# One rounding and one low part per projection weight block in a one-core convolution, chunk-MLP and MoE layer

## The chip, the cores and the metric

The kernel runs on one core of one Trainium2 chip. The metric is the device time in microseconds; the median of three runs before is 1037.75 us (1037.23 to 1037.76).

## The reference

One decoder layer over 512 prompt tokens and 8 samples (T = 520 rows, D = 1024), all in float32. Each branch reads columns of one input projection:

```python
z = jnp.einsum('bld,de->ble', x, w_in)        # 10 roles of 1024 columns
a_bg, a_cg, a_h, b_val, b_gate, c_u, c_v, gate_pre = jnp.split(z, ...)
y_a = (a_bg * causal_dwconv(a_cg * a_h, conv_a_w)) @ w_a_out
y_b = silu(layer_norm(causal_dwconv(b_val * sigmoid(b_gate), conv_b_w) + bias)) @ w_b_out
y_c = (c_u * chunk_spatial_gate(layer_norm(c_v), ...)) @ w_c_out
m = (g_a * y_a + g_b * y_b + g_c * y_c) @ w_o          # g: sigmoids of gate_pre
h = layer_norm(ALPHA * x + m)
y = layer_norm(ALPHA * h + moe_ffn(h))                # 16 experts, grouped top 2
```

## The kernel before

**Split products.** A float32 matrix product is made of three products in TensorE's fp32r format. Each operand is written as a high part, its value rounded to fp32r, and a low part, the difference between value and high part. The product is then hi*hi + hi*lo + lo*hi. ScalarE makes the high part of the weights (`w_hi`) and GpSimd the low part (`w_lo`).

**Blocks.** The projections are 112 blocks, numbered n. A block is 1024 rows by 128 columns of a weight matrix, laid out as 128 partitions by 8 row blocks by 128 columns, so 128x1024 elements. A block costs TensorE 48 matmuls of 260 columns: 8 row blocks, 3 products, 2 halves of the 520 tokens (`project`, L1055; the first block has its own `project_first`, L1077, which runs all of one token half first). The order is: 48 blocks of the six roles of the first stage (columns j = 0 to 7, six roles each), 16 of G_A with w_a_out in turn, 8 of C_U, 16 of G_C with w_c_out, 16 of G_B with w_b_out, and 8 of W_o. After them come the router and the experts.

**Buffers and queues.** `raw`, `w_hi` and `w_lo` each have two slots; block n uses slot n mod 2. SyncE's queue loads block n into `raw` (`load`, L417) when w_lo of block n-2 is made (512 KB, 3.7 us). ScalarE runs in its written order (`next_w`, L739): rounding of block n+1, which waits for its load and for the end of TensorE's block n-1; then the evacuation of block n from PSUM (`evacuate`, L721); then the rounding of n+2, and so on. In between stand table loads, sigmoids of cb (L801) and square roots for the layer norms (`root`, L810). GpSimd follows with `lower` (L586), one difference for each half of the block's eight row blocks. The semaphore `w_split` counts two per block, starting from 4, and `w_rounded` counts two per block.

**What TensorE waits for.** `project` waits for `w_split` to reach 2n+5 ahead of row block 0 and 2n+6 ahead of row block 4, so it starts when the first half is there. W_o's blocks come from `wo`, which is held in SBUF in two parts; their rounding (`round_wo`, L774) and low part (L612 to L616) go by halves, and they use `project` too.

**VectorE beside it.** In the first stage it convolves (`branches`, L1480). While the G_A blocks run, it sums over the columns and squares for the two layer norms: `sum_blocks` (L1539) writes `acc_a` or `acc_b` last (L1546), which TensorE multiplies by a matrix of 1/D (`mean`, L1070). It then divides by the root (`whiten`, L1548), and makes high and low parts of the branches (`split`, L1580: `p_hi`, `p_lo`, `q_hi`, `q_lo`).

Of the kernel before, what the change touches and what calls it, by code (L numbers as in the profile page):

```python
# [22 lines left out]
F32 = mybir.dt.float32  # L23
# [3 lines left out]
ALU = mybir.AluOpType  # L27
ACT = mybir.ActivationFunctionType
# [4 lines left out]
KB = D // P  # L33
# [80 lines left out]
def build(nc, x_prompt, x_sample, state_conv_a, state_conv_b, w_in, conv_a_w, w_a_out, conv_b_w, conv_b_bias,  # L114
# [16 lines left out]
    with ExitStack() as ctx:  # L131
# [13 lines left out]
        def place(name, where, shape, dt=F32, plus=0):  # L145
            return nc.alloc_sbuf_tensor_at(name, shape, dt, offset=at[where] + plus)
# [8 lines left out]
        def sem(name):  # L155
            return ctx.enter_context(nc.semaphore(name))
# [14 lines left out]
        raw = place("raw", "RING", [P, 2, KB, P])  # L171
        w_hi = place("w_hi", "RING", [P, 2, KB, P], F32R, plus=2 * D * 4)
        w_lo = place("w_lo", "RING", [P, 2, KB, P], F32R, plus=4 * D * 4)
# [108 lines left out]
        w_rounded = sem("w_rounded")  # L282
        w_split = sem("w_split")
# [291 lines left out]
        def _(pool):  # L575
# [8 lines left out]
            pool.memset(eps_t[:, 0:1], EPS).then_inc(const_ready, 1)  # L584

            def lower(slot, n):  # L586
                for h in range(2):
                    k = slice(h * KB // 2, (h + 1) * KB // 2)
                    pool.wait_ge(w_rounded, n * 2 + (h + 1))
                    pool.tensor_tensor(w_lo[:, slot, k], raw[:, slot, k], w_hi[:, slot, k].bitcast(F32), ALU.subtract).then_inc(w_split, 1)  # L590

            with pool.Fori(0, N_GA // 6) as j:
                for r in range(6):
                    lower(r % 2, j * 6 + r)
# [14 lines left out]
            with pool.Fori(0, (N_WO - N_GA) // 2) as j:  # L609
                for s in range(2):  # L610
                    lower(s, j * 2 + (N_GA + s))
            for i in range(KB):  # L612
                for h in range(2):
                    k = slice(h * KB // 2, (h + 1) * KB // 2)
# [96 lines left out]
        def _(act):  # L711
            act.sem_inc(evacuated, 2)
            def round_w(slot, use, n):

                act.wait_ge(raw_in[slot], use * 16 + 16)
                act.wait_ge(proj_done, n + 1)
                for h in range(2):
                    k = slice(h * KB // 2, (h + 1) * KB // 2)
                    act.activation(w_hi[:, slot, k], raw[:, slot, k], ACT.Copy).then_inc(w_rounded, 1)  # L719

            def evacuate(n, src, out, func=ACT.Copy):  # L721
                act.wait_ge(proj_done, n + 3)
# [8 lines left out]
            for b in range(4):  # L731
                if b == 3:
                    round_w(0, 0, 0)
                act.wait_ge(x_turned, b + 2)
                act.activation(x_hi[:, :, b * P:(b + 1) * P], x_tile[b][:].rearrange("p h (k t) -> p (h k) t", t=P), ACT.Copy).then_inc(x_rounded, 1)
# [3 lines left out]
            def next_w(s, use, n):  # L739

                round_w(1 - s, use if s == 0 else use + 1, n + 1)
# [271 lines left out]
        def _(pe):  # L1013
# [41 lines left out]
            def project(slot, n, hi, lo, wait_free=True, ready=None):  # L1055

                if wait_free:
                    pe.wait_ge(evacuated, n + 1)
                for k in range(KB):
                    if k % (KB // 2) == 0:  # L1060
                        pe.wait_ge(w_split, n * 2 + (5 + k // (KB // 2)))
                    if ready is not None:
                        pe.wait_ge(ready, k + 1)
                    for w, x in ((w_hi, hi), (w_hi, lo), (w_lo, hi)):
                        for h in range(2):
                            mm = pe.matmul(pr[slot][:, h, 0:HALF], w[:, slot, k, :], x[:, k, h * HALF:(h + 1) * HALF],  # L1066
                                           start=(k == 0 and w is w_hi and x is hi), stop=(k == KB - 1 and w is w_lo))
                mm.then_inc(proj_done, 1)
# [8 lines left out]
            def project_first():  # L1077

                for h in range(2):
                    pe.wait_ge(x_split, 4 + h)  # L1080
                    for k in range(KB):
                        if h == 0 and k % (KB // 2) == 0:
                            pe.wait_ge(w_split, 5 + k // (KB // 2))
                        for w, x in ((w_hi, x_hi), (w_hi, x_lo), (w_lo, x_hi)):
                            mm = pe.matmul(pr[0][:, h, 0:HALF], w[:, 0, k, :], x[:, k, h * HALF:(h + 1) * HALF],
                                           start=(k == 0 and w is w_hi and x is x_hi), stop=(k == KB - 1 and w is w_lo))
                mm.then_inc(proj_done, 1)

            project_first()
            for r in range(1, 6):  # L1090
                project(r % 2, r, x_hi, x_lo)
                if r == 1:
                    setup_rows()
            with pe.Fori(1, KB) as j:
                for r in range(6):
                    project(r % 2, j * 6 + r, x_hi, x_lo)

            def pairs(n0, count, hi, lo, ready):
                with pe.Fori(0, count) as o:
                    project(0, o * 2 + n0, x_hi, x_lo)  # L1100
                    pe.wait_ge(ready, KB)
                    project(1, o * 2 + (n0 + 1), hi, lo)
# [33 lines left out]
            for name, src in (("tailB", tail_b[:]), ("tailA", tail_a[:]), ("tailV", v[:, :, TP:T])):  # L1136
                work_wait(pe, name)
                k = src.shape[2]
# [43 lines left out]
            for b in range(NTB):  # L1182
                n = P if b < 4 else TS
# [12 lines left out]
            for b in range(NTB):  # L1196
                n = P if b < 4 else TS
# [884 lines left out]
```

## Time and profile before

| What | Value |
|---|---|
| Span of the profiled execution | 1037.2 us |
| Timed runs, median | 1037.75 us |
| TensorE matmuls busy | 1007.7 us (97%) |
| VectorE busy | 795.6 us (77%) |
| ScalarE busy | 481.2 us (46%) |
| GpSimd busy | 379.7 us (37%) |
| Chain of waits, by engine | PE 58%, issue 25%, POOL 13%, DVE 3% |
| w_lo differences (L590), 208 | 298.3 us busy, 1455 ns mean |
| w_hi roundings (L719), 208 | 118.9 us busy, 622 ns mean |

The page gives no time of the profiled execution apart from its span; the timed runs lie within 0.6 us of it. In the profile PE is TensorE, DVE VectorE, ACT ScalarE and POOL GpSimd. The busy share of an engine tells how full it is, and the chain of waits tells whose end released the next step, followed back from the last instruction. A row of the timeline gives the start, the length, the engine, the line of the kernel, what is written from what, and how many instructions are merged in the row. In brackets stands how long the engine was idle before it and what ended this.

### The profile page before, as it was taken

What the parts mean: (1) busy time and instruction counts of PE and PEld (TensorE: products, weight loads), DVE (VectorE), ACT (ScalarE), POOL (GpSimd) and SP (SyncE); (2) the same over time, 40 slices, a digit from 0 to 9 for tenths busy, and PEclk for the clock granted to TensorE, in tenths of its full rate; (3) what the DMA queues carried; (4) which work ended last, traced back from release to release, by engine and by line L of the source; (5) the groups of instructions that cost most, each with busy time, mean ns of one, the idle gap of its engine ahead of it and who ended that gap; (6) DMA issues with size and microseconds to landing.
All of it is one profiled execution on the core that took longest, in us unless ns stands there. A gap on an engine that the chain in (4) does not pass through costs nothing.

```text
span 1037.2 us, 19765 instructions
## 1 busy us (share of the span) xinstructions
PE 1007.7 (97%) x7303; PEld 910.3 (88%) x7303; DVE 795.6 (77%) x977; ACT 481.2 (46%) x676; POOL 379.7 (37%) x278
## 2 busy tenths in 40 slices
PE   7999999999999999999999999998999999999995
PEld 7999999999999898999999999986677777777773
DVE  2698889888989996663344488336989898998987
ACT  4232323232322244244442323342888787878865
POOL 3444444444454771445454544420210000000355
PEclk9999999999999999999999999998999999999998
DMA  7433333333333222233324631727999999999475
GB/s 219 126 94 92 90 90 92 91 91 89 93 90 93 82 66 56 70 121 100 101 81 126 203 107 49 307 103 289 401 383 399 389 399 390 401 391 400 163 242 180
DMA packets 147291, 190.54 MB, mean 184 GB/s; under 512 B 6820, under 2 KB 114340, under 8 KB 147229
## 3 DMA queue, kind: packets, MB, share of 16 engines
q1 hardware_dynamic: 140107, 176.74, 48.9%
q0 software_dynamic: 3008, 10.55, 3.2%
q10 hardware_dynamic: 4129, 2.67, 1.0%
q8 instruction: 25, 0.41, 0.2%
q14 instruction: 22, 0.17, 0.1%
HBM read 179.16 MB, written 11.76 MB: 184 GB/s over the span
## 4 chain that ended last, share of the span: by engine, by line
PE 58%; issue 25%; POOL 13%; DVE 3%; ACT 1%; DMA 0%; POOLq 0%; DVEq 0%; ACTq 0%
PE pr L1066 28%; PE pr L1259 16%; POOL w_lo L590 12%; PE work L1259 8%; PE work L1235 1%; PE work L1149 1%; PE pr L1300 1%; PE pr L1279 1%; DMA hs<-h_rows,ids 0%; PE work L1176 0%; PE work L1125 0%; DVE y_a L1996 0%; PE pr L1224 0%; PE pr L1168 0%; DVE work L1987 0%
## 5 line engine op out<-in xcount | busy, mean ns | idle before, releaser
L590 POOL TENSOR_TENSOR w_lo<-raw,w_hi 128x512 fp32r<-128x512 f32 x208 | 298.3, 1455 | 334.9 <-ACT w_hi L719 334.9
L1066 PE MATMUL pr<-x_hi,w_hi 128*128 128x260 f32 x1264 | 254.9, 283 | 0.2 <-POOL w_lo L590 0.2
L1066 PE MATMUL pr<-x_hi,w_lo 128*128 128x260 f32 x1264 | 254.8, 283 | 0.0
L1066 PE MATMUL pr<-x_lo,w_hi 128*128 128x260 f32 x1264 | 254.3, 283 | 0.0
L723 ACT ACTIVATE ev<-pr 128x520 f32<-128x520 f32 x96 | 58.2, 606 | 377.6 <-PE pr L1066 377.6
L1066 PEld LDWEIGHTS pr<-x_hi,w_hi 128*128 128x128 f32 x1264 | 194.9, 188 | 0.5 <-POOL w_lo L590 0.4
L1066 PEld LDWEIGHTS pr<-x_hi,w_lo 128*128 128x128 f32 x1264 | 194.9, 188 | 0.0
L1066 PEld LDWEIGHTS pr<-x_lo,w_hi 128*128 128x128 f32 x1264 | 194.3, 188 | 0.0
L1508 DVE SCALAR_TENSOR_TENSOR work<-b_pad,par,work 128x512 f32<-128x512 f32 x224 | 148.2, 743 | 0.0
L719 ACT ACTIVATE w_hi<-raw 128x512 fp32r<-128x512 f32 x208 | 118.9, 622 | 4.5 <-issue 2.2
L627 POOL DMA_INDIRECT hs<-h_rows,ids x15 | 19.3, 1287 | 247.5 <-DVE ids L1782 247.5
L1259 PE MATMUL pr<-ring,hs_hi 128*96 128x512 f32 x246 | 97.7, 397 | 0.0
L1259 PE MATMUL pr<-ring,hs_lo 128*96 128x512 f32 x246 | 96.7, 393 | 0.0
L1686 DVE TENSOR_TENSOR w_up_lo<-w_up,ring 128x1024 fp32r<-128x1024 f32 x64 | 75.2, 1219 | 18.8 <-ACT ring L855 18.7
L855 ACT ACTIVATE ring<-w_gate 128x1024 fp32r<-128x1024 f32 x64 | 67.8, 1062 | 24.1 <-PE pr L1259 10.6
L1686 DVE TENSOR_TENSOR w_down_lo<-w_down,ring 128x1024 fp32r<-128x1024 f32 x64 | 75.4, 1216 | 1.7 <-ACT ring L855 1.7
L1686 DVE TENSOR_TENSOR w_gate_lo<-w_gate,ring 128x1024 fp32r<-128x1024 f32 x64 | 75.4, 1215 | 0.8 <-ACT ring L855 0.7
L1568 DVE TENSOR_TENSOR ev<-ev,ev 128x520 f32<-128x520 f32 x16 | 11.9, 743 | 79.9 <-ACT ev L723 79.9
L855 ACT ACTIVATE ring<-w_down 128x1024 fp32r<-128x1024 f32 x64 | 65.6, 1053 | 4.6 <-PE pr L1259 4.0
L855 ACT ACTIVATE ring<-w_up 128x1024 fp32r<-128x1024 f32 x64 | 62.4, 1046 | 2.1 <-PE pr L1251 1.8
L1259 PEld LDWEIGHTS pr<-ring,hs_lo 128*96 128x96 f32 x246 | 39.7, 161 | 17.2
L1259 PEld LDWEIGHTS pr<-ring,hs_hi 128*96 128x96 f32 x246 | 39.7, 162 | 15.9
(395 smaller groups left out, 1771.2 us busy)
## 6 DMA issues: line engine op xcount, KB each, us to landing
raw<-in_w_in_dram SPq DMA_DIRECT2D x80, 512.0 KB, 3.7
w_gate<-in_expert_w_gate_dram SPq DMA_DIRECT2D x16, 2048.0 KB, 14.1
w_up<-in_expert_w_up_dram SPq DMA_DIRECT2D x16, 2048.0 KB, 12.7
w_down<-in_expert_w_down_dram SPq DMA_DIRECT2D x16, 2048.0 KB
y_rows<-y_out SPq DMA_DIRECT2D x14, 384.0 KB
raw<-in_w_a_out_dram SPq DMA_DIRECT2D x8, 512.0 KB, 3.6
raw<-in_w_c_out_dram SPq DMA_DIRECT2D x8, 512.0 KB, 3.7
raw<-in_w_b_out_dram SPq DMA_DIRECT2D x8, 512.0 KB, 3.7
```

Of the source, the lines that this page charges most:

```text
L590: pool.tensor_tensor(w_lo[:, slot, k], raw[:, slot, k], w_hi[:, slot, k].bitcast(F32), ALU.subtract).then_inc(w_split, 1)
L627: pool.indirect_dma_start(out=hs[:], out_offset=None, in_=h_rows, in_offset=bass.IndirectOffsetOnAxis(ap=ids[:, m % 2:m % 2 + 1], axis=0)) ...
L719: act.activation(w_hi[:, slot, k], raw[:, slot, k], ACT.Copy).then_inc(w_rounded, 1)
L723: act.activation(out, src[:, :, 0:HALF], func).then_inc(evacuated, 1)
L855: act.activation(rounded(kind, i, last, opening, slots), chunk(kind, s, i), ACT.Copy).then_inc(ps.hi[kind], 1)
L1066: mm = pe.matmul(pr[slot][:, h, 0:HALF], w[:, slot, k, :], x[:, k, h * HALF:(h + 1) * HALF], start=(k == 0 and w is w_hi and x is hi), sto ...
L1149: mm = pe.matmul(work[TILE[f"sp{q}"]][:, i, c * P:(c + 1) * P], vt[:, c, g * P:(g + 1) * P], ws_t[:, g, :], start=True, stop=True)
L1235: mm = pe.transpose(work[0][:, k // 4, k % 4 * C:(k % 4 + 1) * C], source[:, (k % 2 * 4 + k // 2) * P:(k % 2 * 4 + k // 2 + 1) * P], ident ...
L1259: mm = pe.matmul(out(h), x[:, k, :], w[:, cols], start=(k == 0 and x is hi and w is w_hi_i), stop=(k == k_of * CH - 1 and x is lo))
L1508: do(dve.scalar_tensor_tensor(acc, b_pad[:, k:k + TP], col(j, R_CONVB + k), acc, ALU.mult, ALU.add))
L1568: do(dve.tensor_tensor(gate[:], gate[:], prod[:], ALU.mult))
L1686: dve.tensor_tensor(chunk(kind, s, i, w_e_lo), chunk(kind, s, i), rounded(kind, i, last, opening, slots).bitcast(F32), ALU.subtract).then_ ...
```

## The change

Each block loaded into `raw` is rounded by one ScalarE operation of 128x1024 and its low part is made by one GpSimd operation of 128x1024; before it was two of 128x512 on each engine. Both now add 2 to their semaphore at the end. TensorE waits once per block, ahead of row block 0, for the whole. W_o's blocks keep their halves on ScalarE and GpSimd, but TensorE waits for both at the start of the block there too, because they use the same `project`.

```diff
             def lower(slot, n):
-                for h in range(2):
-                    k = slice(h * KB // 2, (h + 1) * KB // 2)
-                    pool.wait_ge(w_rounded, n * 2 + (h + 1))
-                    pool.tensor_tensor(w_lo[:, slot, k], raw[:, slot, k], w_hi[:, slot, k].bitcast(F32), ALU.subtract).then_inc(w_split, 1)
+                pool.wait_ge(w_rounded, n * 2 + 2)
+                pool.tensor_tensor(w_lo[:, slot], raw[:, slot], w_hi[:, slot].bitcast(F32), ALU.subtract).then_inc(w_split, 2)
...
                 act.wait_ge(proj_done, n + 1)
-                for h in range(2):
-                    k = slice(h * KB // 2, (h + 1) * KB // 2)
-                    act.activation(w_hi[:, slot, k], raw[:, slot, k], ACT.Copy).then_inc(w_rounded, 1)
+                act.activation(w_hi[:, slot], raw[:, slot], ACT.Copy).then_inc(w_rounded, 2)
...
                 for k in range(KB):
-                    if k % (KB // 2) == 0:
-                        pe.wait_ge(w_split, n * 2 + (5 + k // (KB // 2)))
+                    if k == 0:
+                        pe.wait_ge(w_split, n * 2 + 6)
...
                     for k in range(KB):
-                        if h == 0 and k % (KB // 2) == 0:
-                            pe.wait_ge(w_split, 5 + k // (KB // 2))
+                        if h == 0 and k == 0:
+                            pe.wait_ge(w_split, 6)
```

## Rows read from the trace of the kernel before

**Rows 1.** The page: busy us, share of the span and instructions; shares of the chain by line

```profile
PE 1007.7 (97%) x7303; PEld 910.3 (88%) x7303; DVE 795.6 (77%) x977; ACT 481.2 (46%) x676; POOL 379.7 (37%) x278
...
PE pr L1066 28%; PE pr L1259 16%; POOL w_lo L590 12%; PE work L1259 8%; PE work L1235 1%; PE work L1149 1%; PE pr L1300 1%; PE pr L1279 1%; DMA hs<-h_rows,ids 0%; PE work L1176 0%; PE work L1125 0%; DVE y_a L1996 0%; PE pr L1224 0%; PE pr L1168 0%; DVE work L1987 0%
```

**Rows 2.** The timeline (start us, us, engine, line, tiles, count), one usual block

```profile
316.69 0.61 ACT L723 ACTIVATE ev<-pr 128x520 f32<-128x520 f32 x1 [4.12 <-PE pr L1066]
...
317.19 1.14 ACT L719 ACTIVATE w_hi<-raw 128x512 fp32r<-128x512 f32 x2
...
322.45 0.60 ACT L723 ACTIVATE ev<-pr 128x520 f32<-128x520 f32 x1 [4.12 <-PE pr L1066]
...
317.89 2.54 POOL L590 TENSOR_TENSOR w_lo<-raw,w_hi 128x512 fp32r<-128x512 f32 x2 [3.23 <-ACT w_hi L719]
...
322.26 0.40 PE L1066 MATMUL pr<-p_hi,w_hi 128*128 128x260 f32 x2
```

**Rows 3.** The timeline, the first block

```profile
11.03 1.25 PE L1030 MATMUL pr<-ident 128*128 128x128 f32 x10
...
11.88 1.15 ACT L719 ACTIVATE w_hi<-raw 128x512 fp32r<-128x512 f32 x2 [0.59 <-DMA raw<-in_w_in_dram]
...
12.60 5.02 POOL L590 TENSOR_TENSOR w_lo<-raw,w_hi 128x512 fp32r<-128x512 f32 x4 [10.76 <-ACT w_hi L719]
...
14.01 0.36 PE L1085 MATMUL pr<-x_hi,w_hi 128*128 128x260 f32 x1 [1.72 <-POOL w_lo L590]
```

**Rows 4.** The timeline, DVE, POOL and PE, 321 to 357 us

```profile
321.02 2.33 DVE L1542 TENSOR_TENSOR sq<-v 128x2080 f32<-128x2080 f32 x1
...
339.72 3.30 DVE L1542 TENSOR_TENSOR sq<-sq 128x2080 f32<-128x2080 f32 x1
...
354.45 1.74 DVE L1546 TENSOR_TENSOR acc_b<-sq 128x520 f32<-128x520 f32 x1
...
336.92 11.20 POOL L590 TENSOR_TENSOR w_lo<-raw,w_hi 128x512 fp32r<-128x512 f32 x4 [4.95 <-ACT w_hi L719]
...
356.24 1.15 PE L1074 MATMUL work<-acc_b,mean_w 128*128 128x260 f32 x4 [2.24 <-DVE acc_b L1546]
```

**Rows 5.** The timeline, ACT, PE and DVE, 372 to 383 us

```profile
372.87 1.15 ACT L719 ACTIVATE w_hi<-raw 128x512 fp32r<-128x512 f32 x2
...
374.99 0.51 PE L1066 MATMUL pr<-p_hi,w_hi 128*128 128x260 f32 x2 [0.33 <-POOL w_lo L590]
...
377.34 5.53 DVE L1554 TENSOR_TENSOR v<-v,std 128x4160 f32<-128x4160 f32 x1
```

**Rows 6.** The timeline, ACT and DVE, 485 to 489 us

```profile
485.23 1.16 ACT L719 ACTIVATE w_hi<-raw 128x512 fp32r<-128x512 f32 x2
...
488.56 0.61 ACT L723 ACTIVATE ev<-pr 128x520 f32<-128x520 f32 x1 [0.87 <-PE pr L1066]
...
486.27 1.59 DVE L1584 TENSOR_TENSOR p_lo<-cb,p_hi  x1
```

**Rows 7.** The timeline, POOL and PE, the first block of W_o

```profile
645.41 1.27 POOL L616 TENSOR_TENSOR w_lo<-wo,w_hi 128x512 fp32r<-128x512 f32 x1 [3.45 <-ACT w_hi L780]
...
646.68 0.48 PE L1066 MATMUL pr<-q_hi,w_hi 128*128 128x260 f32 x2
```

**Rows 8.** The groups of GpSimd and ScalarE: line, engine, tiles, shapes, count, busy us, mean ns, idle and releaser

```profile
L590 POOL TENSOR_TENSOR w_lo<-raw,w_hi 128x512 fp32r<-128x512 f32 x208 | 298.3, 1455 | 334.9 <-ACT w_hi L719 334.9
...
L707 POOL TENSOR_TENSOR y_b<-y_a,ln_rows 128x1024 f32<-128x1024 f32 x3 | 7.0, 2356 | 5.1 <-ACT y_a L975 5.1
...
L719 ACT ACTIVATE w_hi<-raw 128x512 fp32r<-128x512 f32 x208 | 118.9, 622 | 4.5 <-issue 2.2 <-DMA raw<-in_w_in_dram 2.1
...
L855 ACT ACTIVATE ring<-w_down 128x1024 fp32r<-128x1024 f32 x64 | 65.6, 1053 | 4.6 <-PE pr L1259 4.0 <-ACT y_out L887 0.5
```

**Rows 9.** The timeline, DVE, one column of the first stage

```profile
184.69 0.70 DVE L1485 TENSOR_TENSOR a_pad<-ev,ev 128x520 f32<-128x520 f32 x1 [2.11 <-ACT ev L723]
```

**Rows 10.** Busy time by stretch (PE, PEld, DVE, ACT, POOL; clock, DMA, GB/s)

```profile
1030.00:1031.00 1.00, 0.00 (x0) 0.00 (x0) 0.95 (x1) 0.28 (x1) 1.00 (x1) 0.59 0.41 164
```

## The prediction

> **What bounds the kernel now.** I read the busy times first, then the chain of waits, then the waits, then the timeline where they pointed. TensorE is busy 97% of the span [rows 1], so anything that leaves it without work is paid in full and what runs beside it is free. The chain names w_lo of GpSimd for 12%, but that is not yet a loss: it says who released a block, not that the block came late. So I take a usual block first. Call E the moment at which ScalarE starts to evacuate a finished block. The two halves are rounded from E + 0.50, GpSimd starts at E + 1.20 and is through at E + 3.74; TensorE starts the next block at E + 5.57 and the next evacuation begins at E + 5.76 [rows 2]. Both halves are there 1.8 us before the first is wanted, and the second is wanted only half a block (2.9 us) later still. The blocks that matter are those in which this chain starts late or GpSimd is held up. The waits and the timeline show these: the first block, which TensorE entered after 1.72 us of waiting for w_lo [rows 3]; the stretch from 321 to 384 us, where VectorE and GpSimd hold each other up [rows 4, 5]; three blocks whose rounding starts behind a table load [rows 6]; and the first block of W_o [rows 7].
>
> **Prices.** A rounding of 128x512 is 0.62 us, one of 128x1024 to the same type 1.05 us; a GpSimd difference of 128x512 is 1.29 us when nothing holds it (half of the pair of 2.54, with the overlap) and one of 128x1024 took 2.36 us at its only other place, of which I take 2.35 [rows 2, 8]. GpSimd started 0.08 us after the rounding ended (0.70 less 0.62) and TensorE some 0.1 us after w_lo did. So the chain of a whole block, from the start of rounding, is 1.05 + 0.08 + 2.35 = 3.48 us. Before, the first half needed 0.70 + 1.29 = 1.99 and both 3.24. The merged block is complete 0.24 us later than the two halves were, and what TensorE wants at the block's start comes 1.49 us later than before.
>
> **Usual blocks, 0 us.** w_lo is now complete at E + 3.98, 1.6 us before E + 5.57; what hides the 1.49 us is TensorE's own work on the block before. If that cover went, each of some 100 blocks would cost up to 1.49 us. The DMA of the block after next is released 0.24 us later, with 4 us to spare (the release at E + 3.98, 3.7 us for the transfer, wanted at E + 12.0). ScalarE and GpSimd save about 0.1 and 0.2 us of busy time a block, which nobody waits for. The wait dropped in the middle of TensorE's block was already met, and I saw no gap at it: 0 us.
>
> **The first block, +1.5 us.** Rounding starts at 11.88, so w_lo would be whole at 11.88 + 3.48 = 15.36 and TensorE would start at 15.47 instead of 14.01 [rows 3]. Nothing covers it, and all later stages hang on TensorE or on what it releases. The low part of x, which it also wants, is ready before. Bounds: 1.3 (a 128x1024 difference of 2.2) and 1.6.
>
> **321 to 384 us, +1.0 us.** The rows first. A VectorE difference or sum with both inputs in SBUF is stretched by about 1 us whenever GpSimd is at w_lo: 128x2080 took 2.33 us alone and 3.30 here, 128x520 took 0.70 alone and 1.74 here; four GpSimd halves took 11.20 us instead of 5.1 [rows 4, 9]. The times fit strict turns: an operation waits for the one in progress on the other engine, then runs for its full length less some 0.12 us. With turns, a merged block waits for one VectorE operation, not two, then keeps VectorE out for 2.2 us at once. Walked through:
> Block at 341.29: evacuation at 335.72 (1.20 before the GpSimd start), GpSimd would come at 337.35, wait for the VectorE operation that ends at 339.7, and end at 341.89. TensorE starts 0.7 late.
> VectorE then has its 128x2080 at 344.11 instead of 343.02, the next merged difference takes 344.11 to 346.33, the sums of v end at 348.2. The sums of cb follow: 128x2080 from 348.9 to 351.26, GpSimd to 353.48, 128x1040 to 354.61, and acc_b from 354.64 to 355.34, as the next merged difference arrives only at 355.35. Before it ended at 356.19. TensorE waited 2.24 us for exactly this [rows 4], so the 0.7 us is swallowed and TensorE is 0.85 us ahead here.
> Block at 374.99: a square root and two table loads sit ahead of its rounding, which starts at 372.87; it was late already. It starts at 372.87 + 3.48 + 0.10 = 376.45, 1.46 later [rows 5].
> Block after it: a VectorE product of 128x4160 (4.49 us unhindered, 5.53 here, [rows 5]) stands ahead of GpSimd. If it goes first, w_lo is ready some 1.1 us late, against a stall of 0.5 us in the block's middle before: +0.55.
> Sum: -0.85 + 1.46 + 0.55 = +1.16. A tie at 355.3 us (GpSimd ahead of VectorE) shifts VectorE by 2 us and gives +0.5 by the same walk. I take +1.0; bounds -0.8 (only the VectorE gain remains) and +2.0 (it fails, the two losses stay).
>
> **Three blocks behind a table load, +2.8 us.** In the stage that multiplies by G_C, ScalarE does a sigmoid of cb and then loads a table ahead of the rounding: 485.23, and again at 508.30 and 531.37. The next block of TensorE starts 0.2 us before the evacuation at 488.56, at 488.36 [rows 6]. GpSimd would come at 485.23 + 1.13 = 486.36, 0.09 us behind VectorE's p_lo, which started at 486.27 and needs 0.70 alone. So it ends at 486.97 + 2.22 = 489.19, TensorE starts at 489.29: 0.93 us late, three times 2.8 us. If GpSimd gets there first it ends at 488.71 and each costs 0.45, 1.3 us in all. The first half was ready at 487.2 before, so none of this was felt.
> The Trainium skill, "SBUF — State Buffer", section "SBUF: two separate sides", says that VectorE and GpSimd share a port pair under an exclusive lock that whoever starts first keeps for its whole instruction. By that rule VectorE's 0.09 us decides these three blocks and the figure is 2.8; were the port shared by bandwidth instead, both would be slower and no tie would matter. The turns seen in the timeline agree, and it is the rule that speaks against one long GpSimd operation.
>
> **First block of W_o, +0.2 us.** Its two halves stay, but TensorE now wants both at its start. The second ends at 645.41 + 1.27 = 646.68, just where TensorE began [rows 7]: 0.1 us for the semaphore and 0.1 for VectorE's work ahead of it, which meets a longer GpSimd operation. Bounds 0 and 0.5.
>
> **Sum.** 1.5 + 1.0 + 2.8 + 0.2 = 5.5 us. The page has a span of 1037.2 us; the three timed runs have 1037.23 to 1037.76, so the profile stands for them and I add to the median: 1037.75 + 5.5 = **1043.2 us**.
>
> **Rivals.**
> (a) Not slower: VectorE's gain is larger than its price. Place: the statistics stretch. If acc_b is done before TensorE asks, the whole 2.24 us goes, and if GpSimd wins the three ties: 1.5 - 2.24 + 1.46 + 1.3 = +2.0, 1039.7 us, inside the noise. It decides if acc_b ends before 354.0. For: VectorE is the last one there. Against: GpSimd's lengths hardly shrink, so turns can only be moved, not saved; my walk gives 355.34.
> (b) All hidden, the rounding in halves never mattered: 1037.8. For: the usual block. Against: the 1.72 us wait at the first block, measured.
> (c) VectorE falls behind: in the first stage it waits 2.11 us a column for ScalarE [rows 9]. Two turns of 2.2 instead of 1.1 us use that up; a third would make it late. At 1 us over in each of eight columns it is +8, 1051. Against: one column has about three operations that meet GpSimd, and some now miss it.
> (d) The clock. TensorE would stand idle from 12.28 (11.03 + 1.25) to 15.47, 3.2 us [rows 3]. Idle for 2.24 us it kept its full 2.4 GHz [rows 4]; at the end it is at 0.59 on average in the microsecond from 1030, after 3.6 us without a matmul [rows 10]. If it fell, the first block (5.7 us at the full clock) would run partly at 1.2 GHz: up to 5.7, I take +3.3: 1046.5.
>
> **Chances.** My forecast with its own range of 1041 to 1045.5: 0.70. (a) 0.08, (b) 0.05, (c) 0.06, (d) 0.11. A difference under 0.2% (2.1 us) cannot be told from none by this measurement. Slower: forecast, (c), (d) and a fifth of (a), less a few hundredths for sites of mine that may not stall: 0.84. Same: 0.13. Faster: 0.03, as no removed operation lies on the path except through VectorE. The range 1040.0 to 1047.0 leaves out (b), most of (a) and (c).
>
> **What would show it.** The first projection matmul at 15.4 to 15.5; w_lo 128x1024 at 2.35 us at the least, 2.6 us on average, and the rounding 1.05; TensorE waiting some 0.9 us for w_lo three times between 484 and 540, and about 1.9 us in one block near 375; acc_b's wait shorter than 2.24 us. I am wrong if w_lo takes much over 2.4 us when unhindered (then the usual block's 1.6 us shrinks), if the first matmul comes at 14, or if the three blocks go without a wait.

## The result and the profile after

The changed kernel takes 1046.9 us (median of 4 runs, 1046.71 to 1047.31) against 1037.76 us before (4 runs, 1037.23 to 1037.94). The ratio is 1.0089, 95% interval 1.0075 to 1.0103: slower by 9.1 us, where 5.5 us were forecast. The measured 1046.9 us lies above the forecast's own range of 1041 to 1045.5 us and 0.1 us inside the wider one of 1040.0 to 1047.0 us. The profiled execution has a span of 1044.8 us and took 1046.71 us, so 1.9 us lie around the span.

The page of the changed kernel, busy times, chain by line, and the groups of GpSimd and ScalarE:

```profile
PE 1009.5 (97%) x7303; PEld 910.4 (87%) x7303; DVE 799.6 (77%) x977; ACT 471.7 (45%) x572; POOL 349.9 (33%) x174
...
PE pr L1062 57%; PE pr L1255 16%; PE work L1255 8%; POOL w_lo L588 2%; PE work L1231 1%; DMA raw<-in_w_in_dram 1%; PE work L1145 1%; PE pr L1081 1%; DVE sq L1538 1%; DVE sq L1540 1%; PE pr L1296 1%; PE pr L1275 1%; ACT w_hi L715 1%; DVE sq L1533 0%; DVE v L1528 0%
...
L588 POOL TENSOR_TENSOR w_lo<-raw,w_hi 128x1024 fp32r<-128x1024 f32 x104 | 269.6, 2592 | 371.8 <-ACT w_hi L715 371.8
...
L715 ACT ACTIVATE w_hi<-raw 128x1024 fp32r<-128x1024 f32 x104 | 109.4, 1052 | 3.4 <-issue 2.3
```

GpSimd saved 30 us of busy time and ScalarE 9.5 us against [rows 1, 8], and none of it is in the result. The share of w_lo in the chain fell from 12% to 2% while the time that TensorE waits for w_lo rose from 2.2 to 8.8 us. The chain tells who released a step, not whether the step was late; the waits tell that. TensorE's waits in the first 700 us of the kernel before (total us, times, longest):

```profile
PE work L1074 <- DVE acc_b L1546: 2.2, 1, 2.2
PE pr L1085 <- POOL w_lo L590: 1.7, 1, 1.7
...
PE pr L1066 <- POOL w_lo L590: 0.5, 2, 0.3
```

And of the changed kernel:

```profile
PE pr L1062 <- POOL w_lo L588: 5.4, 6, 1.6
PE pr L1081 <- POOL w_lo L588: 3.4, 1, 3.4
...
PE work L1070 <- DVE acc_b L1542: 0.6, 1, 0.6
PE pr L1062 <- issue: 0.4, 1, 0.4
```

And the timeline of the changed kernel at the places of [rows 3 to 7]:

```profile
10.75 1.25 PE L1026 MATMUL pr<-ident 128*128 128x128 f32 x10
...
11.68 1.06 ACT L715 ACTIVATE w_hi<-raw 128x1024 fp32r<-128x1024 f32 x1 [1.07 <-DMA raw<-in_w_in_dram]
...
15.39 0.56 PE L1081 MATMUL pr<-x_hi,w_hi 128*128 128x260 f32 x1 [3.39 <-POOL w_lo L588]
...
340.34 4.17 POOL L588 TENSOR_TENSOR w_lo<-raw,w_hi 128x1024 fp32r<-128x1024 f32 x1 [5.44 <-ACT w_hi L715]
...
344.57 0.51 PE L1062 MATMUL pr<-x_hi,w_hi 128*128 128x260 f32 x2 [0.19 <-POOL w_lo L588]
...
357.13 0.70 DVE L1542 TENSOR_TENSOR acc_b<-sq 128x520 f32<-128x520 f32 x1
...
378.10 0.51 PE L1062 MATMUL pr<-p_hi,w_hi 128*128 128x260 f32 x2 [1.62 <-POOL w_lo L588]
...
378.75 4.49 DVE L1550 TENSOR_TENSOR v<-v,std 128x4160 f32<-128x4160 f32 x1
379.56 5.91 POOL L588 TENSOR_TENSOR w_lo<-raw,w_hi 128x1024 fp32r<-128x1024 f32 x1 [1.51 <-ACT w_hi L715]
...
385.52 0.51 PE L1062 MATMUL pr<-x_hi,w_hi 128*128 128x260 f32 x2 [1.41 <-POOL w_lo L588]
...
490.69 0.70 DVE L1580 TENSOR_TENSOR p_lo<-cb,p_hi  x1
...
490.85 2.77 POOL L588 TENSOR_TENSOR w_lo<-raw,w_hi 128x1024 fp32r<-128x1024 f32 x1 [5.32 <-ACT w_hi L715]
...
493.67 0.51 PE L1062 MATMUL pr<-q_hi,w_hi 128*128 128x260 f32 x2 [0.74 <-POOL w_lo L588]
...
654.59 0.47 PE L1062 MATMUL pr<-q_hi,w_hi 128*128 128x260 f32 x2 [0.39 <-issue]
```

To find where the time went I matched the 104 evacuations that follow a block of the first five stages in both traces and took the difference of their starts, the lag. A site that costs nothing leaves the lag as it was. It is 2.69 us at the first evacuation, 2.58 from the third on, constant to 0.01 us through the rest of the first stage, and then moves only at these places: +0.35, +0.32, -1.62, +0.2, +1.29, +1.23 between 336 and 393 us (together +1.75, their sum but for rounding), +0.10 later, three times +0.98 at the blocks behind a table load, and +0.49 in TensorE at the first block of W_o. That is 7.86 us at the second block of W_o, against 7.6 between the spans (0.26 comes back later). So the usual block costs 0.00, as forecast, and the forecast's sites are the sites. The missing 3.6 us are 1.1 us at the start (2.58 for 1.5), 0.75 us between 336 and 393 us (1.75 for 1.0), 0.3 us at the smaller places, and 1.5 us between 7.6 in the spans and 9.1 in the medians: the profiled execution of before was itself over 1 us longer than a typical one, which the last two experiments explain.

### The profile page after: what moved, and what is told of

Same layout as the page of the kernel before. It is cut to its first block, busy times and chain, and to the rows that moved or that the text cites. A ratio compares the mean times of both kernels' runs of the same rounds, so it can differ in the third digit from the quotient of the medians.

```text
span 1044.8 us, 19478 instructions
## 1 busy us (share of the span) xinstructions
PE 1009.5 (97%) x7303; PEld 910.4 (87%) x7303; DVE 799.6 (77%) x977; ACT 471.7 (45%) x572; POOL 349.9 (33%) x174
## 4 chain that ended last, share of the span: by engine, by line
PE 88%; DVE 5%; ACT 2%; POOL 2%; DMA 1%; issue 1%; SPq 0%; ACTq 0%; DVEq 0%; POOLq 0%
PE pr L1062 57%; PE pr L1255 16%; PE work L1255 8%; POOL w_lo L588 2%; PE work L1231 1%; DMA raw<-in_w_in_dram 1%; PE work L1145 1%; PE pr L1081 1%; DVE sq L1538 1%; DVE sq L1540 1%; PE pr L1296 1%; PE pr L1275 1%; ACT w_hi L715 1%; DVE sq L1533 0%; DVE v L1528 0%
## 5 line engine op out<-in xcount | busy, mean ns | idle before, releaser
L588 POOL TENSOR_TENSOR w_lo<-raw,w_hi 128x1024 fp32r<-128x1024 f32 x104 | 269.6, 2592 | 371.8 <-ACT w_hi L715 371.8
L715 ACT ACTIVATE w_hi<-raw 128x1024 fp32r<-128x1024 f32 x104 | 109.4, 1052 | 3.4 <-issue 2.3
L851 ACT ACTIVATE ring<-w_up 128x1024 fp32r<-128x1024 f32 x64 | 62.5, 1047 | 2.1 <-PE pr L1247 1.9
L1062 PE MATMUL pr<-q_hi,w_hi 128*128 128x260 f32 x256 | 52.0, 284 | 2.6 <-POOL w_lo L588 2.2
```

The lines of the kernel that those rows point to most:

```text
L588: pool.tensor_tensor(w_lo[:, slot], raw[:, slot], w_hi[:, slot].bitcast(F32), ALU.subtract).then_inc(w_split, 2)
L715: act.activation(w_hi[:, slot], raw[:, slot], ACT.Copy).then_inc(w_rounded, 2)
L851: act.activation(rounded(kind, i, last, opening, slots), chunk(kind, s, i), ACT.Copy).then_inc(ps.hi[kind], 1)
```

## The experiments

The main question: does TensorE lose by waiting for the whole low part where that is made late (Theory 1 of the first runs), or do the long operations themselves cost (Theory 2)? Each expectation names its own. Times are medians; "before" is what the kernel before had on the same chip beside them, 1037.9 us for the first four kernels, 1038.4 for the next four, 1038.1 for the two after them.

| Kernel | us | ratio to before (95%) |
|---|---|---|
| wait alone | 1049.4 | 1.0112 (1.0097 to 1.0128) |
| first block in halves | 1046.0 | 1.0076 (1.0062 to 1.0090) |
| gap filled | 1046.0 | 1.0072 (1.0059 to 1.0086) |
| G_C in halves | 1044.1 | 1.0060 (1.0046 to 1.0074) |
| G_A in halves | 1043.7 | 1.0050 (1.0035 to 1.0064) |
| W_o waits in halves | 1046.2 | 1.0074 (1.0058 to 1.0090) |
| all four in halves | 1037.9 | 1.0002 (0.9989 to 1.0015) |
| quarters, sums merged | 1041.8 | 1.0028 (1.0016 to 1.0039) |
| rounding alone | 1041.0 | 1.0028 (1.0018 to 1.0037) |
| sums merged alone | 1040.1 | 1.0022 (1.0011 to 1.0032) |

**The wait alone.** The kernel before, operations in halves, TensorE waiting once (the same edit in `project_first` is not shown):

```diff
-                    if k % (KB // 2) == 0:
-                        pe.wait_ge(w_split, n * 2 + (5 + k // (KB // 2)))
+                    if k == 0:
+                        pe.wait_ge(w_split, n * 2 + 6)
```

> The kernel before, with TensorE's single wait per block as the only edit; rounding and low part stay in halves. Theory 1 (what costs is that TensorE wants the whole low part at the block's start, with the lost clock of the first block behind it): first projection matmul about 1.25 us later than before, the clock falls in the gap, three waits of about 0.75 us in the G_C stage, some 3 us in the statistics stretch, in all 1045 to 1047 us, about as slow as the full change. Theory 2 (what costs is the long GpSimd operation, which keeps VectorE out): at most +1.5 us, 1038 to 1039.5 us.

It is slower than the whole change, and above the 1045 to 1047 us of Theory 1. The lag is 2.42 us at the start and jumps by 4.32 at 346 us, where two halves, each of which waits for a VectorE operation, are now both awaited:

```profile
339.23 11.16 POOL L590 TENSOR_TENSOR w_lo<-raw,w_hi 128x512 fp32r<-128x512 f32 x4 [4.95 <-ACT w_hi L719]
...
346.51 0.80 PE L1066 MATMUL pr<-x_hi,w_hi 128*128 128x260 f32 x2 [2.75 <-POOL w_lo L590]
```

2.75 us of the 4.32 are this wait. The other 1.57 are the clock, which fell behind it. Busy time by stretch (PE, PEld, DVE, ACT, POOL, then clock, DMA, GB/s):

```profile
347.00:348.00 1.00, 1.00 (x7) 1.00 (x7) 0.96 (x2) 0.00 (x0) 1.00 (x1) 0.50 0.10 28
```

At acc_b 2.52 us came back and at the block behind the square root 2.38 were lost again; the three blocks behind a table load cost 0.75 to 0.78 each, as expected. In the changed kernel the long operation took 4.17 us with its wait for VectorE, and TensorE waited 0.19 us at this block. Once TensorE wants the whole, one long GpSimd operation (one turn) is better than two short ones. Theory 2 fell.

**First block in halves; G_C in halves; G_A in halves; W_o's waits in halves.** The changed kernel, with operations and waits in halves (parts = 2) in one place each, the edits for the first block and for G_C shown:

```diff
-            def lower(slot, n):
+            def lower(slot, n, parts=1):
...
-                    round_w(0, 0, 0)
+                    round_w(0, 0, 0, 2)
...
-            pairs(N_GC, KB, q_hi, q_lo, c_split)
+            pairs(N_GC, KB, q_hi, q_lo, c_split, 2)
```

> The full change, with only the first block back in halves (rounding, low part, wait). Theory 1: the first matmul comes back to 14.0 us, the clock stays at 1.00 there, the span falls by 2.7 us from 1044.8 to 1042.1; the timed runs, which lie 2.1 us above the profiled span after and 0.5 us before, fall further, to 1042.6 to 1043.2 us, if their surplus is clock lost in this place, too. Rival: the surplus comes from elsewhere and the timed runs fall by only 2.7 us, to 1044.2.

TensorE starts at 12.96 after 1.69 us idle and all of the start's loss is gone from the lag, 1.06 us ahead of before's profile at the first evacuation. That lead is not the kernel's: the rounding began at 10.83 here, 1.05 us earlier than before, as the weights had landed earlier. From there to the first matmul it took 2.13 us, as in before (3.71 in the changed kernel). Later places lag as in the changed kernel. The median of 1046.0 meets neither number of the expectation (1042.6 to 1043.2, rival 1044.2). Its executions spread over 3 us (1043.78 to 1046.92), so the total says little; the profiled one has a span of 1042.0, 2.8 less than after.

> The full change, with the 16 blocks of the G_C stage back in halves on all three engines. Theory 1: the three waits of 0.98 us are gone and nothing else changes: span 1041.9, timed 1043.9 us. Theory 2 (long GpSimd operations all over): a gain well under 2.9 us or none.

The three steps of 0.98 us are gone and nothing else moves; 1044.1 is 2.8 us under the changed kernel.

> The full change, with the 16 blocks of the G_A stage (the statistics stretch) back in halves. Theory 1: the stretch gives back 1.75 us (evacuation lag falls from 4.33 to 2.58 us over it): span 1043.1, timed 1045.2 us. VectorE's gain goes too: TensorE waits 2.2 us for acc_b again instead of 0.6. If long GpSimd operations cost VectorE more than they give, the gain would be over 3 us.

The steps after the square root are gone, and acc_b is still 1.19 us early: TensorE waited 1.02 us for it, where 2.2 were expected. That was not in my walk: I had put all of the gain at acc_b down to the long operations, and here are short ones.

```diff
-                project(i % 2, N_WO + i, q_hi, q_lo, wait_free=i < 2, ready=None if i else merged_split)
+                project(i % 2, N_WO + i, q_hi, q_lo, wait_free=i < 2, ready=None if i else merged_split, parts=2)
```

> The full change, but TensorE waits by halves again in the W_o blocks alone (their rounding and low part were in halves all along). The lag of the first W_o block goes: 0.44 us less, span 1044.4, timed 1046.4 us. One more theory: the 0.4 us gap behind the short bias matmuls is where the clock falls in some executions (it did in the profile of the busy-gap kernel, at 653 us, for 1.7 us); then the timed runs gain up to 1.5 us, to 1045.0.

The total can't show half a microsecond. The trace does: TensorE's lag behind before is 7.19 us ahead of W_o and 7.20 at its second block, where the changed kernel goes from 7.37 to 7.86. The evacuation ahead still comes 0.44 us late in both, as ScalarE waits for VectorE's centring of W_o (a cast ahead of it took 2.51 us beside GpSimd's long operation, against 1.40 before); with halves TensorE doesn't feel it.

**All four in halves.** 71 of the 104 blocks are still merged (the trace has 71 GpSimd differences of 128x1024); the 79 of the expectation is a miscount.

> The full change with all four places back in halves: the first block, the G_A stage, the G_C stage and TensorE's wait in W_o. Merged are 79 blocks: the rest of the first stage, C_U and G_B. Theory 1: everything is given back, as usual blocks cost nothing: within 0.2% of before, 1037 to 1039 us. If the merged operations cost something in every block, 79 blocks of even 0.05 us are 4 us: 1041.8.

1037.9 us: the whole loss is given back while two thirds of the blocks keep the long operations and the single wait. The interval, 0.9989 to 1.0015, allows 1.6 us over 71 blocks, 0.02 us a block; the lag in the trace doesn't move over them. So a usual block costs nothing, and the loss lies in the four places.

**Gap filled.** The changed kernel, with 36 transposes in place of 10 ahead of the first block:

```diff
-                    for _ in range(10):
+                    for _ in range(36):
                         pe.transpose(pr[0][:, 0, 0:P], ident[:], ident[:])
```

> The full change, with 36 instead of 10 spare transposes ahead of the first block, so that TensorE is not idle while it waits; the first block starts as late as with the change. If the granted clock is what makes the start dearer than 1.4 us: clock 1.00 from 14 to 19 us, first evacuation 1.3 us earlier than with the change, span 1043.4, timed 1044.0 to 1045.5 us. Rival (the clock plays no part, the delay is all w_lo): no change from 1046.9 us.

TensorE started at 14.86 after 0.52 us idle and its granted clock stayed at 1.00. Busy time by stretch of the changed kernel, and then of this one (PE, PEld, DVE, ACT, POOL, then clock, DMA, GB/s):

```profile
15.00:18.00 3.00, 2.61 (x12) 2.64 (x13) 0.00 (x0) 0.00 (x0) 2.57 (x2) 0.50 0.49 149
18.00:19.00 1.00, 1.00 (x9) 1.00 (x9) 0.00 (x0) 0.00 (x0) 0.00 (x0) 0.86 1.14 341
```

```profile
15.00:18.00 3.00, 3.00 (x26) 3.00 (x27) 0.00 (x0) 0.00 (x0) 2.07 (x1) 1.00 0.70 201
...
653.00:654.00 1.00, 1.00 (x10) 1.00 (x9) 0.93 (x3) 0.99 (x4) 0.12 (x1) 0.90 0.99 381
654.00:656.00 2.00, 2.00 (x11) 2.00 (x11) 1.97 (x2) 0.32 (x1) 2.00 (x2) 0.50 1.02 401
```

The clock of 0.50 is the level of 1.2 GHz, with 12 matmuls recorded in 3 us, and 1.00 that of 2.4 GHz, with 26. The start's lag is 0.85 us instead of 2.69: 0.53 of the 1.84 us are an earlier start (the rounding began at 11.13, not 11.68), and 1.31 are the clock. In this execution the clock fell at the start of W_o instead, which took 1.5 us of the gain back (a lag of 6.04 us at the first matmul of W_o and 7.52 at the second block).

**A faster kernel?** The kernel before, with the first block in quarters and merged operations for the blocks 49 to 60, those beside the sums (GpSimd's difference for block 48, too). To count four quarters, `w_split` starts from 2 instead of 4 and the first two loads wait for nothing, which is not shown; they start at 3.19 us as before:

```diff
-                    round_w(0, 0, 0)
+                    for q in range(4):
+                        k = slice(2 * q, 2 * q + 2)
+                        act.activation(w_hi[:, 0, k], raw[:, 0, k], ACT.Copy).then_inc(w_rounded, 1)
...
-            gate_pairs(N_GA, 0, 4)
+            gate_pairs(N_GA, 0, 4, parts=1)
```

> The kernel before, with two edits that follow from the experiments: the first block in quarters (rounding, low part, wait), and the merged operations only for blocks 49 to 60, where they let acc_b end earlier. First matmul 0.8 us earlier, block after the means 0.8 us earlier, the late blocks as before: 1.4 us less, 1036.4 us, 0.9987 of before. Rival: the merged blocks of the stretch give nothing without what follows them, and small VectorE ties decide: 1037 to 1038.5 us.

A miss. TensorE's first evacuation came 1.82 us earlier, and TensorE then ran into the next late thing, a load:

```profile
27.78 2.92 PE L1055 MATMUL work<-ident,sb_tok 120*128 120x120 f32 x16 [3.19 <-DMA sb_tok<-in_state_conv_b_dram]
```

The clock fell behind that wait too (0.57 from 28 to 31 us). Up to this point the kernel had lost 2.95 us net. In five other traces (the two of before, first block in halves, all four in halves, sums merged alone) this transpose starts at 25.94 to 26.84, with a wait of up to 0.85 us, right behind the landing of sb_tok. So, as an estimate from these traces, the start of the kernel before can gain about half a microsecond before sb_tok decides. Why sb_tok landed another 1 us later here I did not settle.

**Rounding alone.** The kernel before, with ScalarE's operation merged and all else in halves:

```diff
-                for h in range(2):
-                    k = slice(h * KB // 2, (h + 1) * KB // 2)
-                    act.activation(w_hi[:, slot, k], raw[:, slot, k], ACT.Copy).then_inc(w_rounded, 1)
+                act.activation(w_hi[:, slot], raw[:, slot], ACT.Copy).then_inc(w_rounded, 2)
```

> The kernel before with the rounding alone made by one operation of 128x1024; GpSimd's differences and TensorE's waits stay in halves. Theory 1 (the loss is TensorE waiting for the second half's low part, and the long GpSimd operation only moves turns): GpSimd's first half starts 1.05 instead of 0.62 after the rounding begins, so 0.4 us later, at the first block (+0.4); at the three blocks behind a table load the first half is ready at 487.7 at the latest, before the TensorE block begins, so 0 there; the stretch of the sums within 0.5 us either way. Sum 0 to +0.9, 1037.3 to 1038.7. Theory 2 (a rounding of 128x1024 on ScalarE delays the evacuations or GpSimd throughout): over 1040. With the kernel with the wait alone (1049.4) this says whether the operations or the wait carry the loss.

1041.0: the range of Theory 1 missed, and the number named for Theory 2 was met, but not by its mechanism. The evacuations of the usual blocks do not move. Two things do. TensorE's start is 0.52 us later (0.4 was expected), and the clock fell behind it, for another 1.5 us. And at 378 us VectorE came first:

```profile
378.07 4.49 DVE L1552 TENSOR_TENSOR v<-v,std 128x4160 f32<-128x4160 f32 x1
378.39 9.60 POOL L590 TENSOR_TENSOR w_lo<-raw,w_hi 128x512 fp32r<-128x512 f32 x4 [1.14 <-ACT w_hi L717]
...
383.74 0.51 PE L1064 MATMUL pr<-x_hi,w_hi 128*128 128x260 f32 x2 [1.67 <-POOL w_lo L590]
```

Before, GpSimd began 0.10 us ahead, at 377.24, and VectorE's product took 5.53 us [rows 5]. Now the product took its 4.49 and GpSimd's first half waited for all of it: +1.45 us.

**Sums merged alone.** The kernel before with the merged operations for the blocks 49 to 60 (GpSimd's from 48) and no other edit.

> The kernel before, with one rounding and one GpSimd difference for the blocks 49 to 60 alone, the ones beside VectorE's sums; no other block changed, the first block neither. Theory 1 (fewer, longer turns bring acc_b early by 1.6 us, seen in the whole change and in the kernel with the quartered first block; the halves behind the square root keep the later loss small): acc_b 1.5 us earlier, +0.6 lost before it, 0 to +1.7 in the first block of C_U: between -0.9 and +0.8, 1037.0 to 1038.7. Theory 2 (what is won at acc_b is lost in full by the next wait of TensorE, as block 62 showed in the kernel with the quartered first block): within 0.3 us of before, or slower. A gain of over 0.9 us would speak against both.

1040.1, slower. acc_b was 1.54 us early, 0.64 had been lost ahead of it, and +1.63 came back at the same product of VectorE, which started 0.29 us ahead of GpSimd (376.57 and 376.86). The gain is lost in full (Theory 2), and against a typical execution of before there was little to gain, as the next pair shows. I found no version that beats before.

**Both kernels profiled a second time**, unchanged.

> The kernel before, unchanged, profiled a second time. Its first profile has a span of 1037.2 us where its timed executions mostly have 1035.9 to 1036.8. Theory 1: that execution lost about 1.2 us at acc_b by a tie between VectorE and GpSimd (three experiments with GpSimd in halves there show acc_b 1.2 us earlier, and TensorE waiting 1.0 us instead of 2.24): the second profile shows a wait for acc_b of 1.0 us and a span near 1036. Theory 2: the wait of 2.24 us belongs to the kernel before in every execution, and the span differs by something else (a late start, the clock): the wait is 2.2 us again.

> The changed kernel, profiled a second time. Theory 1 (the stalls are of the program, the clock's fall at the start of its idle time of 3.4 us): TensorE waits 3.4 us for w_lo at the first block and the clock is at 0.50 behind it, three waits of about 0.9 us between 484 and 545, 1.6 and 1.4 us near 378 and 385, 0.6 us for acc_b; span 1044.5 to 1045.5. Theory 2 (a part of them are ties that fall differently from execution to execution): one or more of these waits is missing or differs by over 0.3 us.

The kernel before took 1037.2 us (span 1035.4), the changed one 1044.9 (span 1042.9). First the timeline of the first execution of before at 348 us, then of the second:

```profile
348.70 4.62 POOL L590 TENSOR_TENSOR w_lo<-raw,w_hi 128x512 fp32r<-128x512 f32 x2 [0.58 <-ACT w_hi L719]
348.71 3.47 DVE L1542 TENSOR_TENSOR sq<-cb 128x2080 f32<-128x2080 f32 x1
```

```profile
348.93 2.33 DVE L1542 TENSOR_TENSOR sq<-cb 128x2080 f32<-128x2080 f32 x1
348.95 9.08 POOL L590 TENSOR_TENSOR w_lo<-raw,w_hi 128x512 fp32r<-128x512 f32 x4 [0.62 <-ACT w_hi L719]
...
355.25 1.14 PE L1074 MATMUL work<-acc_b,mean_w 128*128 128x260 f32 x4 [1.02 <-DVE acc_b L1546]
```

In the first, GpSimd started 0.01 us ahead and VectorE's operation took 3.47 us; in the second VectorE was 0.02 us ahead, took 2.33, and acc_b was there 1.2 us sooner. Theory 1 for the kernel before holds: about half of the wait of 2.24 us on which the forecast built its gain came from a tie that this one execution had lost. The same 1.0 us stands in the traces of G_A in halves, all four in halves and rounding alone.

The second profile of the changed kernel has the same stalls from 336 us on (+0.34, +0.33, -1.61, +0.19, +1.31, +1.18, three of 0.97 to 1.01, +0.45), each within 0.05 us. Only the start differs: here the weights had landed before ScalarE was free for them, the rounding began at 10.94 and not at 11.68, TensorE waited 2.45 us, and the clock held:

```profile
10.94 1.05 ACT L715 ACTIVATE w_hi<-raw 128x1024 fp32r<-128x1024 f32 x1
...
14.66 0.36 PE L1081 MATMUL pr<-x_hi,w_hi 128*128 128x260 f32 x1 [2.45 <-POOL w_lo L588]
```

So Theory 2's sentence holds for the start and Theory 1's for the rest. The first profile of the changed kernel set against this second one of before gives 1044.8 - 1035.4 = 9.4 us between spans, near the 9.1 of the medians.

## Why the prediction was right, and where it was not

The sign and the sites were right; the sum was 3.6 us short. The time left the forecast's own range (to 1045.5) and stayed in the wider one (to 1047.0) by 0.1 us. That is partly luck: the wider range had room for rival (d) at +3.3 us, and what filled the room was a fall of 1.3 us together with 1.5 us from a profile of before that was longer than usual, which no term or rival held. In us, by the lag in the first pair of profiles (before and after) and in the second pair:

| Term | forecast | first profiles | second profiles |
|---|---|---|---|
| usual blocks | 0 | 0.0 | 0.0 |
| start, to the third evacuation | 1.5 | 2.58 | 0.31 |
| 321 to 393 us | 1.0 | 1.75 | 2.96 |
| three blocks behind a table load | 2.8 | 2.94 | 2.96 |
| first block of W_o | 0.2 | 0.49 | 0.5 |
| difference of the spans | 5.5 | 7.6 | 7.5 |

(A step of 0.1 at a later block belongs to both columns; after the start of W_o 0.26 us come back in the first and 0.7 are added in the second. The first column holds 1.3 us of the clock and the second none; there part of the start's 0.90 us was covered by a wait for sb_tok that before had, 0.53 us. What comes after W_o isn't the change's: from the first matmul on acc_a behind W_o to the end it takes 341.8 and 341.0 us in the two executions of before, 341.5 and 341.7 in those of after.)

**Usual blocks: right.** The operations were 1.05 and 2.35 to 2.6 us as priced, TensorE's 1.6 us of cover held, and the kernel with all four places in halves confirms it.

**First block: the chain right, the rival (d) came on top.** From the start of rounding to the first matmul it took 15.39 - 11.68 = 3.71 us, 0.12 more than forecast, as GpSimd started 1.21 us behind the rounding and not 1.13. TensorE started 1.38 us later than before, against 1.46. The other 1.31 of the 2.69 us is the clock. I had given (d) 0.11 with a price of 3.3 on top; it occurred in the first profile of after at less than half of that, and not in the second. The fall can be told apart from the later start (lag of the first evacuation less that of the first matmul): 1.3 for after, 1.5 for the wait alone, 1.5 for rounding alone, 1.5 for G_C in halves (2.72 less 1.21), and 0.0 where the clock held. The step that failed was "I take +3.3", and the comparison with an idle time of 2.24 us elsewhere as a reason that it would not fall. The trace of before had a case that spoke against it, in the routing of tokens to experts: there the clock fell at 716 us, with no idle time over 2.07 us ahead of it and TensorE busy for a third of the time from 713 on. The timeline, and the busy time by stretch with the clock third from the right:

```profile
713.66 0.21 PE L1207 MATMUL work<-mb,tri 128*128 128x16 bf16 x2 [2.07 <-DVE mb L1746]
```

```profile
713.00:716.00 3.00, 1.01 (x25) 0.86 (x25) 1.82 (x9) 1.06 (x1) 0.00 (x0) 1.00 1.00 410
716.00:717.00 1.00, 0.23 (x3) 0.23 (x4) 1.00 (x5) 0.00 (x0) 0.00 (x0) 0.58 0.11 45
717.00:720.00 3.00, 3.00 (x18) 3.00 (x18) 1.42 (x11) 0.00 (x0) 2.02 (x2) 0.50 0.42 111
```

**321 to 393 us: each step named, two mis-sized.** The block at 341 lagged 0.35, and the next one 0.32, for the 0.7 forecast. acc_b ended at 357.13 + 0.70 = 357.83, 1.64 later than before, where TensorE was by then 3.25 late (2.58 + 0.67), so 1.6 came back; against the 0.67 lost that is -0.95 net for a forecast -0.85. The block behind the square root cost 1.29 for 1.46. The one after it, where VectorE's product goes first (378.75, and GpSimd's 5.91 us from 379.56), cost 1.23 for 0.55: TensorE waited 1.41 us there for the 1.1 forecast, and the stall in before that this replaces, put at 0.5 us, was 0.18:

```profile
384.07 0.51 PE L1066 MATMUL pr<-x_hi,w_hi 128*128 128x260 f32 x2 [0.18 <-POOL w_lo L590]
```

An unlisted 0.2 us lies between. The deeper error is the base. The 2.24 us that TensorE waited for acc_b were taken as a property of the kernel; 1.2 of them belonged to one execution. With 1.0 us to win the stretch costs 2.96, and this 1.2 is most of the 1.5 us by which the medians stand further apart than the spans of the first profiles. "The profile stands for them", said of its span of 1037.2, was the failed step: an execution of before takes about 1.8 us more than its span, as the second does (1037.22 for 1035.4), which by estimate puts the first at 1039.0, above all three timed runs.

**Three blocks behind a table load: right.** p_lo started at 490.69 and GpSimd at 490.85 took 2.77 us: 0.16 behind VectorE, where I had 0.09, and the steps are 0.98 for 0.93 (TensorE itself waited 0.74 us three times, where some 0.9 was named). The Trainium skill, "SBUF — State Buffer", section "SBUF: two separate sides", has the port pair locked by whoever starts first for its whole instruction. The trace agrees at every tie found here: the earlier starter had its unhindered length (0.70, 2.33, 4.49 us), by a lead as short as 0.02 us.

**First block of W_o: right in kind, at the upper bound.** 0.49 to 0.54 for 0.2: the 0.1 for the semaphore is there, and VectorE's work ahead, taken at 0.1, is 0.44.

**The rivals.** (a) would have needed acc_b before 354.0 and GpSimd first in the ties; neither came. (b) fell with the first block. (c) did not occur: no step in the first stage. The forecast mechanism accounts for most of the loss, and (d) for 1.3 us of it in some executions.

What stays open: what makes the clock fall in one execution and not in another, and which share of the 9.1 us it has in the median. The other three timed executions of the changed kernel have spans of 1044.7 to 1045.3 us, like the first profile (1044.8, the clock fell) and unlike the second (1042.9, it held); this suggests that it fell in most of them, but doesn't show it.

## What to carry to other kernels

Merging operations on an engine off the bound saves time only where somebody waits for that engine; here 30 us less of GpSimd was worth nothing, and the coarser grain cost at the few blocks whose producer starts late, while 71 of the 104 blocks could keep it at no cost. List these blocks first, with the start of their producer against the start of their consumer, and keep the halves there. Before a forecast builds on one large wait in one trace, look at what decided it: if two engines started within 0.1 us of each other there, the wait may be gone in the next execution, so set the span plus what lies around it against the timed runs.

## What the hardware showed beyond that

- A tie between VectorE and GpSimd of 0.01 to 0.02 us decided 1.2 us at the end of a stage, in two executions of the same program (waits of 2.24 and 1.02 us for acc_b).
- TensorE's granted clock fell from 1.00 to 0.50 behind the idle time ahead of the first block in the profiles with 2.95 us idle and with 3.4 (three of them); but it also fell behind 2.19 us (rounding alone) and did not behind 2.74 us (G_A in halves) or 2.45 (the second profile of after). Behind 2.75 us at 346 us it fell, too (the wait alone). In all 14 profiles it fell in the routing of tokens to experts, between 712 and 725 us, with no idle time over 2.1 us ahead of it. The longest idle time alone doesn't decide it. Each fall that could be priced cost 1.3 to 1.6 us.
- Executions of one program differ by 1 to 6 us (all four in halves: 1037.23 to 1043.18), so steps of half a microsecond can be read in a trace and not in a time.
